# Query-key and indexer products on stacked high and low halves, keys and values projected first

**Profiler page.** One profiled execution on the slowest core, in us unless ns is written; L12 is line 12 of the kernel. 1 busy time (PEld: TensorE's weight loads), 2 busy tenths in 40 slices (PEclk: granted clock), 3 DMA queues, 4 the chain that ended last, 5 costly groups with the idle time before them and its releaser, 6 DMA issues. The chain is left out here.

```text
span 2660.0 us, 30271 instructions
## 1 busy us (share of the span) xinstructions
PE 2380.9 (90%) x10362; PEld 1710.7 (64%) x10362; DVE 2056.5 (77%) x2560; ACT 1471.9 (55%) x1898; POOL 346.2 (13%) x306
## 2 busy tenths in 40 slices
PE   7999596899999999399997999999868999999990
PEld 4444385688888887344444567776567888888870
DVE  5999845799999987528998577773167999999875
ACT  2454641688888886125113344444306888888871
POOL 0888400100000000300111000000001000000002
PEclk9999797899999999699997999999958999999995
DMA  9200012999999997800002000000066999999985
GB/s 315 67 1 11 0 40 107 371 400 399 400 400 399 402 400 274 305 26 1 1 0 79 9 16 9 9 9 1 11 261 230 399 400 401 399 401 400 400 306 197
DMA packets 229091, 548.86 MB, mean 206 GB/s; under 512 B 15161, under 2 KB 31617, under 8 KB 228768
## 3 DMA queue, kind: packets, MB, share of 16 engines
q1 hardware_dynamic: 209840, 495.41, 49.4%
q0 software_dynamic: 13824, 50.34, 5.0%
q10 hardware_dynamic: 5344, 2.03, 0.3%
HBM read 497.42 MB, written 58.20 MB: 209 GB/s over the span
## 5 line engine op out<-in xcount | busy, mean ns | idle before, releaser
L2439 DVE TENSOR_TENSOR m_ring_low<-ring,m_hw 128x1024 fp32r<-128x1024 f32 x384 | 456.4, 1224 | 39.1 <-ACT m_hw L2106 38.0
L1757 DVE TENSOR_TENSOR m_ring_low<-ring,m_hw 128x1024 fp32r<-128x1024 f32 x384 | 455.8, 1223 | 39.2 <-ACT m_hw L1491 38.3
L1491 ACT ACTIVATE m_hw<-ring 128x1024 fp32r<-128x1024 f32 x384 | 399.3, 1059 | 97.1 <-PE ps L93 75.6
L2106 ACT ACTIVATE m_hw<-ring 128x1024 fp32r<-128x1024 f32 x384 | 399.6, 1059 | 90.4 <-PE ps L93 78.6
L91 PE MATMUL ps<-m_hw,m_xhl 128*128 128x512 f32 x1024 | 411.6, 402 | 8.4 <-DVE m_xhl L2455 4.2
L93 PE MATMUL ps<-m_hw,m_xhl 128*128 128x512 f32 x1024 | 406.1, 397 | 0.0
L92 PE MATMUL ps<-m_ring_low,m_xhl 128*128 128x512 f32 x1024 | 405.2, 396 | 0.0
L463 PE MATMUL ps<-c_hnT,ring 128*128 128x512 f32 x512 | 224.4, 599 | 5.0 <-DMA ring<-in_conv_w_in_dram 3.7
L91 PEld LDWEIGHTS ps<-m_hw,m_xhl 128*128 128x128 f32 x1024 | 193.9, 189 | 52.5 <-DVE m_xhl L2455 4.8
L1007 PE MATMUL ps<-ring 128*128 128x512 f32 x512 | 223.4, 593 | 2.4 <-DVE a_score L1213 2.4
L93 PEld LDWEIGHTS ps<-m_hw,m_xhl 128*128 128x128 f32 x1024 | 193.8, 189 | 45.9
(11 more groups left out here) (337 smaller groups left out, 3486.9 us busy)
## 6 DMA issues: line engine op xcount, KB each, us to landing
ring<-in_moe_w_gate_dram SPq DMA_DIRECT2D x64, 2048.0 KB, 16.6
ring<-in_moe_w_up_dram SPq DMA_DIRECT2D x64, 2048.0 KB, 16.8
ring<-in_moe_w_down_dram SPq DMA_DIRECT2D x64, 2048.0 KB, 15.7
y_dram<-m_y SPq DMA_DIRECT2D x32, 512.0 KB, 14.0
y_dram<-m_hr SPq DMA_DIRECT2D x32, 512.0 KB, 14.2
ring<-in_conv_w_in_dram SPq DMA_DIRECT2D x16, 512.0 KB, 7.3
ring<-in_attn_w_in_dram SPq DMA_DIRECT2D x4, 2048.0 KB, 25.7
y_dram<-in_x_dram SPq DMA_DIRECT2D x15, 512.0 KB, 20.8
```

What stands on the lines that cost most here:

```text
L1491: act.activation(hw[:, at % AHEAD, :], src, ACT.Copy).then_inc(high, 1)
L1757: dve.tensor_tensor(lowp(u, q), raw(u, q), hw[:, at % AHEAD, :].bitcast(F32), ALU.subtract).then_inc(low, 1)
L2106: act.activation(hw[:, at % AHEAD, :], src, ACT.Copy).then_inc(high, 1)
L2439: dve.tensor_tensor(lowp(u, q), raw(u, q), hw[:, at % AHEAD, :].bitcast(F32), ALU.subtract).then_inc(low, 1)
```

**Old kernel.**

| | before |
|---|---|
| median of 3 runs | 2650.63 us |
| the profiled execution, its own time | 2662.07 us |
| its span in the trace | 2660.0 us |
| TensorE (PE) busy | 2380.9 us, 90% |
| VectorE (DVE) busy | 2056.5 us, 77% |
| ScalarE (ACT) busy | 1471.9 us, 55% |
| GpSimd (POOL) busy | 346.2 us, 13% |
| granted TensorE clock, mean share of full speed | 0.935 |

**Task.**

```python
def dsa_attention(h, w_in, k_ln_g, k_ln_b, w_out):        # S = D = 1024
    q, k, v, qi, ki, wi = jnp.split(h @ w_in, splits, axis=-1)
    # q: 16 heads of 64; k, v: 4 heads of 64; qi: 8 indexer heads of 64; ki: 64; wi: 8
    ki = layer_norm(ki, k_ln_g, k_ln_b)
    # partial_rope on q, k, qi and ki; wi scaled
    ...
    # for each block of 128 queries:
    dots = jnp.einsum('bthd,bsd->bths', qi_t, ki)
    score = jnp.einsum('bths,bth->bts', jax.nn.relu(dots), wi_t)   # -inf where not admissible
    _, idx = lax.top_k(score, 256)
    # logits = q . k[idx] / 8, softmax over the selected keys, o = p @ v[idx]
    ...
    return out @ w_out
```

**Modification.**

- Indexer dots: the query tile is turned with its high half (float32r) in rows 0 to 63 and the rest, the low half, in rows 64 to 127, one 128-row operand for each head. The keys are held as high and low, each in both halves of the rows. A dot is two float32r products, against the high keys and against the low ones. The queries of tiles 0 and 1, which no dot uses, are not projected.
- Query-key products in the same way: `Q_hl` holds two tiles, `K_high` and `K_low` all keys. ScalarE makes the high halves, GpSimd the low ones, and a DMA moves the low queries to the other 64 rows.
- Keys and values are projected before the queries: those of three tiles in steps among the dots (one step of 8 after every third dot), the other five right after them.
- The dots go round 4 PSUM banks in place of 6. 112 rounds of the search come ahead of the heads in place of 118; the sharing rule spreads the other 80.
- The memsets of the zero rows are gone.

```diff
+        K_high = nc.alloc_sbuf_tensor_at("a_K_high", [P, NKV, S], F32R, offset=nc.sbuf_base - 4 * NKV * S)
...
-        qiT = sb("qiT", [P, IH // 2, S])
-        kiT = V[:, :, :].rearrange("p t c -> p (t c)").rearrange("p (a s) -> p a s", a=2)
+        K_low = sb("K_low", [P, NKV, S], F32R)
+        QI = (T - 2) * P
+        qi_hl = nc.alloc_sbuf_tensor_at("a_qi_hl", [P, IH, QI], F32R, offset=g.h_at)
+        ki_hl = nc.alloc_sbuf_tensor_at("a_ki_hl", [P, 2, S], F32R, offset=g.h_at + 4 * IH * QI)
+        Q_hl = nc.alloc_sbuf_tensor_at("a_Q_hl", [P, 2, 2, KT, P], F32R, offset=g.ring_at + 4 * (KT * S + 3 * CH))
+        q_low = nc.alloc_sbuf_tensor_at("a_q_low", [P, KT, P], F32R, offset=g.ring_at + 4 * KT * S)
...
-        NB = 6
+        NB = 4
...
+        NQI = T - 2
+        KV_STEP, KV_EARLY = 3, 3
...
-        EARLY = 118
+        EARLY = 112
...
+            def shift(i):
+                sp.wait_ge(q_lowed, 2 * i + 2)
+                sp.dma_start(Q_hl[ROWS_OF[1], i % 2, 0, :, :].bitcast(F32), q_low[ROWS_OF[0], :, :].bitcast(F32)).then_inc(q_shifted[i % 2], 16)
+                sp.dma_start(Q_hl[ROWS_OF[0], i % 2, 1, :, :].bitcast(F32), q_low[ROWS_OF[1], :, :].bitcast(F32)).then_inc(q_shifted[i % 2], 16)
             sp.wait_ge(proj_done, T)
             sp.dma_start(w_out, g.dram["attn_w_out"][0].rearrange("(k p) n -> p k n", p=P)).then_inc(wout_loaded, 16)
-            sp.wait_ge(qT_ready, 3 * T)
+            shift(0)
+            shift(1)
+            sp.wait_ge(qT_ready, 2 * T)
...
+                if i >= 2:
+                    shift(i)
...
+            def k_to_low(i):
+                pool.wait_ge(k_high, i + 1)
+                pool.tensor_tensor(K_low[:, :, i * P:(i + 1) * P], ktmp[i % 2], K_high[:, :, i * P:(i + 1) * P].bitcast(F32), ALU.subtract).then_inc(k_low, 1)
...
+            def q_to_low(i):
+                pool.wait_ge(q_high, i + 1)
+                if i >= 1:
+                    pool.wait_ge(q_shifted[(i - 1) % 2], 32 * ((i - 1) // 2 + 1))
+                for a in range(2):
+                    rows = ROWS_OF[a]
+                    pool.tensor_tensor(q_low[rows, :, :], QT[rows, i, :, :], Q_hl[rows, i % 2, a, :, :].bitcast(F32), ALU.subtract).then_inc(q_lowed, 1)
...
+                rotate(qtok[i % 2], H, i, q_roped)
+            pool.wait_ge(q_turned, 2 * T)
+            for i in range(T):
+                q_to_low(i)
...
+            def copy_qi(j):
+                act.wait_ge(qi_turned, j + 1)
...
+                act.activation(qi_hl[:, :, j * P:(j + 1) * P], turned_qi_ps(j), ACT.Copy).then_inc(qi_ready, 1)
...
+            for j in range(NQI):
+                act.wait_ge(qi_done, j + 1)
+                if j >= 2:
+                    act.wait_ge(qi_low, j - 1)
+                act.activation(tokI[j % 2], ps[:, j % 2, :], ACT.Copy).then_inc(qi_copied, 1)
...
+                if j >= 1:
+                    copy_qi(j - 1)
+                act.wait_ge(qi_roped, j + 1)
+                if j >= 2:
+                    act.wait_ge(qi_turned, j - 1)
+                act.activation(tok_hl[:, j % 2, :, 0, :], tokI[j % 2].rearrange("p (n d) -> p n d", d=HD), ACT.Copy).then_inc(qi_high, 1)
+                if j == KI_LAG:
...
+                    act.activation(ki_hl[:, 0, :], ps[:, 6:8, :].rearrange("p b n -> p (b n)"), ACT.Copy).then_inc(ki_high, 1)
+            copy_qi(NQI - 1)
+            def copy_kv(i):
+                act.wait_ge(kv_done, i + 1)
+                if i >= 2:
+                    act.wait_ge(k_turned, i - 1)
+                act.activation(ktok[i % 2].rearrange("p (n a d) -> p n a d", a=2, d=HD),
+                               ps[:, 4 + i % 2, 0:KVC].rearrange("p (n d) -> p n d", d=HD).unsqueeze(2).to_broadcast([P, NKV, 2, HD]), ACT.Copy)
+                act.activation(V[:, i, :], ps[:, 4 + i % 2, KVC:2 * KVC], ACT.Copy).then_inc(kv_copied, 1)
+            def copy_k(i):
+                act.wait_ge(k_turned, i + 1)
+                src = ps[:, 6 + i % 2, :].rearrange("p (c q) -> p c q", q=P)
+                if i >= 2:
+                    act.wait_ge(k_low, i - 1)
+                act.activation(ktmp[i % 2], src, ACT.Copy)
+                act.activation(K_high[:, :, i * P:(i + 1) * P], src, ACT.Copy).then_inc(k_high, 1)
...
                 act.activation(ps[:, n % NB, 0:w], ps[:, n % NB, 0:w], ACT.Relu).then_inc(relu_done, 1)
+                t, at = divmod(n, KT * KV_STEP)
+                if at == 2 and 1 <= t <= KV_EARLY:
+                    copy_kv(t - 1)
+                if at == 8 and 2 <= t < KV_EARLY:
+                    copy_k(t - 2)
+            for i in range(KV_EARLY - 1, T):
+                if i >= KV_EARLY:
+                    copy_kv(i)
+                copy_k(i - 1)
...
+            def q_to_high(i):
+                if i >= 2:
+                    act.wait_ge(qk_done, qk_no[("qk", H * (i - 1) - 1)] + 1)
+                act.wait_ge(qT_ready, 2 * i + 2)
+                act.activation(Q_hl[ROWS_OF[0], i % 2, 0, :, :], QT[ROWS_OF[0], i, :, :], ACT.Copy)
+                act.activation(Q_hl[ROWS_OF[1], i % 2, 1, :, :], QT[ROWS_OF[1], i, :, :], ACT.Copy).then_inc(q_high, 1)
...
                     act.activation(junk[:, :], h[:, i, :], ACT.Square, accum_out=ssum[:, i:i + 1]).then_inc(squared, 1)
+                if s >= H and s < NS - H and s % H == SQ_LAG + 2:
+                    q_to_high(s // H + 1)
...
+            def turn_qi(j):
+                pe.wait_ge(qi_low, j + 1)
+                if j >= 2:
+                    pe.wait_ge(qi_ready, j - 1)
+                for n in range(IH):
+                    last = pe.transpose(turned_qi_ps(j)[:, n, :], tok_hl[:, j % 2, n, :, :].rearrange("p a d -> p (a d)").bitcast(F32), ident[:, :])
...
+            for j in range(NQI):
+                if j >= 2:
+                    pe.wait_ge(qi_copied, j - 1)
+                project(j % 2, w_qi, j + 2, HALF).then_inc(qi_done, 1)
+                if j >= 1:
+                    turn_qi(j - 1)
+                if j == KI_LAG:
...
+            turn_qi(NQI - 1)
+            def project_kv(i, k):
...
+                last = pe.matmul(ps[:, 4 + i % 2, :], hnT[:, k, i * P:(i + 1) * P], w_kv[:, k, :], start=(k == 0), stop=(k == KT - 1))
...
+            def turn_k(i):
+                pe.wait_ge(k_roped, i + 1)
+                if i >= 2:
+                    pe.wait_ge(k_high, i - 1)
+                for c in range(4):
+                    last = pe.transpose(ps[:, 6 + i % 2, c * P:(c + 1) * P], ktok[i % 2][:, c * P:(c + 1) * P], ident[:, :])
+                last.then_inc(k_turned, 1)
+            pe.wait_ge(ki_low, 1)
+            pe.wait_ge(qi_ready, NQI)
+            pe.wait_ge(wq_loaded, 48)
             for n, (i, c, hd) in enumerate(dots):
...
                     pe.wait_ge(dots_used, n - NB + 1)
-                pe.matmul(ps[:, n % NB, 0:w], qiT[:, hd // 2, i * P:(i + 1) * P], kiT[:, hd % 2, c:c + w],
-                          start=True, stop=True).then_inc(dots_done, 1)
-            def turn_qk(i, part):
+                for a in range(2):
+                    last = pe.matmul(ps[:, n % NB, 0:w], qi_hl[:, hd, (i - 2) * P:(i - 1) * P], ki_hl[:, a, c:c + w], start=(a == 0), stop=(a == 1))
+                last.then_inc(dots_done, 1)
+                m = n // KV_STEP
+                if n % KV_STEP == KV_STEP - 1 and m < KT * KV_EARLY:
+                    project_kv(m // KT, m % KT)
+                    if m >= KT and m % KT == KT - 1:
+                        turn_k(m // KT - 1)
+            for i in range(KV_EARLY, T):
+                for k in range(KT):
+                    project_kv(i, k)
+                turn_k(i - 1)
...
                 if i >= 2:
                     pe.wait_ge(q_copied, i - 1)
...
+                b = 2 * (i % 2)
                 project(b, w_q0, i, HALF)
-                project(b + 1, w_q1, i, HALF)
+                project(b + 1, w_q1, i, HALF).then_inc(proj_done, 1)
+                if i == 0:
+                    turn_k(T - 1)
                 if i >= 1:
...
+                    turn_q(i - 1, 0)
+                    turn_q(i - 1, 1)
+            turn_q(T - 1, 0)
+            turn_q(T - 1, 1)
...
                     pe.wait_ge(qk_used, no - 1)
+                if s % H == 0:
+                    pe.wait_ge(q_shifted[i % 2], 32 * (i // 2 + 1))
                 for k0 in range(0, keys(s), HALF):
                     w = min(HALF, keys(s) - k0)
-                    last = pe.matmul(ps[:, 2 * (no % 2) + k0 // HALF, 0:w], QT[:, i, c, :], KT_of[a][:, n, k0:k0 + w],
-                                     start=True, stop=True)
+                    for k_part in (K_high, K_low):
+                        last = pe.matmul(ps[:, 2 * (no % 2) + k0 // HALF, 0:w], Q_hl[:, i % 2, a, c, :], k_part[:, n, k0:k0 + w],
+                                         start=(k_part is K_high), stop=(k_part is K_low))
...
+                dve.wait_ge(qi_high, j + 1)
+                if j >= 2:
+                    dve.wait_ge(qi_turned, j - 1)
```

(90 more changed lines are left out.)

53 lines of the change are left out of this document (21 added, 32 removed).

**Estimate beforehand.** It took three engines to bound the kernel in turns, VectorE nearly full in dots and heads, TensorE during query projection; -10 -2 -11 +13 -13 -10 -3 = -36 us gave 2615 us, range 2588 to 2640.

**Outcome.** Faster: a run takes 0.73% less time than it did.

| | before | after |
|---|---|---|
| median | 2641.03 us, 12 runs | 2622.93 us, 12 runs |
| ratio, with its 95% interval | | 0.9927 (0.9904 to 0.995) |
| span of the profiled execution | 2660.0 us | 2633.1 us |
| granted clock, mean of that execution | 0.935 | 0.925 |

A forecast was written before the change was run, and what follows sets the result against it.

The forecast's parts named there:

- Two tiles less, less a longer way for the halves: Indexer query projection: 16 products of 0.87 us left out, -14 us; more transposes and a hop give back about 4: -10.
- Dots: Indexer dots: they stay bound by VectorE, so their halved products bring only 2 us; freed TensorE takes 24 key-value products.
- Six early rounds fewer: Search ahead of the heads: VectorE's early rounds bound this stage; six fewer of 1.90 us each give -11 us.
- The six rounds among the heads: Heads: the six search rounds taken from the early stage come back here, in the longer tiles, about +13 us.
- Last tile: Last tile of the heads, without search: 32 products of 512 columns, each 0.41 us shorter, -13 us.
- Each output 1 to 2 us earlier: Around the seven output products among the heads: TensorE gets ahead by 1 to 2 us each, -10 us.
- Short first tiles: First tiles of the heads, which are short: a gain of 3 us.
- the price of the heads: All heads: +13 us for the moved rounds, -13 last tile, -10 around the outputs, -3 short first tiles.
- the lower clock, together with late first heads: Heads, strongest way to the other side: first heads 20 us late, TensorE granted a lower clock; about 2665 us, no own chance.
- most of it only lengthens its wait for VectorE: Heads beside the search: query-key products shrink by about 58 us on TensorE, most of which only makes it wait for VectorE.

**Why the prediction was right in its range and wrong in its parts.**

Predicted were 2615 us (2588 to 2640), 36 us faster, with 0.62 for more than 1%. Measured were 2622.93 us, 18 us faster or 0.7%: the direction and the range held, the likeliest class did not, and half of the gain was missing. That the time was missed by 8 us only is in part luck. The forecast was counted from 2650.63 us, the median of three runs, and over twelve runs the kernel before took 2641.03 us; this start was 9.6 us too high and hid half of the 18 us by which the gain was overrated.

**The main cause of the gain is the work left out, not the faster products.** With nothing changed in the kernel before but that the indexer queries of the first two tiles aren't projected, it took 2619.95 us, against 2622.93 us for the whole change; the stage shrank by 15.4 us (92.9 to 77.5), the 16 products of 0.87 us and their transposes. While those queries are projected TensorE never waits (before, it was busy for 40.00 of the 40 us from 1140 us on), so the saving arrives in full. All the rest of the change together, the halves, the reordered keys and values, the moved rounds, brings nothing measurable on top.

Step by step:

- *Two tiles less, less a longer way for the halves: -10 us.* Right: -8.1 us in the pair of traces, and about -10 in others (82.6 to 82.8 against 92.9). The halves' price was read as 4 us and is 5: with halves the stage took 82.6 us, with the same tiles left out and plain operands 77.5.
- *Dots: -2 us.* Wrong: they took 2.2 us more (60.2 to 62.4). VectorE bounds them, and the 24 key-value products fit in beside it.
- *Six early rounds fewer: -11 us.* Right: -12.4 us. TensorE had finished and stood still for 26 of the last 27.8 us.
- *The six rounds among the heads: +13 us.* Right where measured by itself: with plain products the heads grew by 14.2 us.
- *Last tile: -13 us.* Mis-sized: 79.4 to 71.4 us, -8. The prediction counted 32 products, but the first three heads of a tile are begun in the tile before, so 26 fall into this stretch; 26 times 0.41 are 11 us.
- *Each output 1 to 2 us earlier, -10 us in all.* Wrong. VectorE's wait for the eight output products was 114.2 us before and is 116.7 us after. TensorE got no further ahead.
- *Short first tiles: -3 us.* Wrong in sign: the second and third tile grew by 5.8 us each, about 3 of these 11.6 us being one more round in each.

The step that failed is the price of the heads, forecast at -13 us in sum (+13 for the rounds, -26 for the shorter products) and measured at +13.4 in the profiled pair. That pair overstates the miss. The profiled execution of the kernel after is 12.5 us above the median of its runs, and where only the wait ahead of the heads was filled, an execution of 2619.86 us had heads of 475.8 us, +1.3 against before. The runs give the terms:

- The rounds cost 14.2 us, as forecast.
- The shorter products brought 16 us in place of 26. With the plain product put back and all else of the change kept, the heads took 491.8 us, against the 475.8. The times agree: the four shortest runs with the plain product put back and the nine shortest of the kernel after have medians of 2640.7 and 2621.9 us, 18.8 us apart.
- Making and moving the halves cost 6.5 us in the heads, a term that the prediction put at nothing there: with plain products and equal rounds the heads took 491.8 us with this work and 485.3 us without.
- The first two tiles of heads were 3.4 us shorter where only the queries were left out, at a better clock (0.73 and 1.00 against 0.52 and 0.92).

Together 14.2 - 16.0 + 6.5 - 3.4 = +1.3 us. Each term is a difference between single traces, and a tile whose code is the same differed by 5.5 us between two of them.

So the products did help, but with the halves they need, the heads as a whole gained nothing: with the same rounds among the heads as before and all the rest of the change they took 471.6 us, and in the kernel before, less two tiles of queries, 471.1 us. The shorter products take about 58 us off TensorE's work (144 widths of 512 columns at 0.41 us less each). Between these two runs TensorE's busy time fell only from 449.6 to 431.6 us, while it was at 1.2 GHz for 97 us in place of 18. Estimated from these rows, 79 us more at half speed are 40 us of lost work, and 40 and 18 make up the 58. That the load acts on the clock is shown by putting the plain product back with all else of the change kept: 35 us at half clock in place of 106 us. What the lower clock costs in time was not separated; with the wait ahead of the heads filled in both, putting the plain product back in the first three tiles alone raised the clock of the second from 0.78 to 0.96, and its time went from 45.8 to 45.4 us.

What was left to TensorE became waits, and the wait that grew is for ScalarE. The transposes of a head wait until ScalarE has copied the turned tiles of the head before: 10.5 us in the heads of the kernel before, 13.6 us with plain products, no halves and the rounds of the kernel after, 20.9 us with the halves made and the product plain, 31.9 us in the kernel after. ScalarE also makes two more copies for each tile, the high halves. In the second tile TensorE waits for the shifted low halves as well: with plain products at nearly full clock and equal rounds this tile took 45.4 us with the halves and 39.9 us without, and 2.5 of these 5.5 us are that wait. How the rest divides stays open.

The prediction named the lower clock, together with late first heads, as the way to 2665 us. The clock did fall, and the first heads were not late: their halves had landed at 1407.9 us, 17 us before VectorE was done. The clock should have stood in the sum. The prediction says of the shorter products that "most of it only lengthens its wait for VectorE". That the granted clock falls where TensorE waits more (1.00 to 0.91 in the stretches beside the search) was not drawn from it, and the wait that grew is the one for ScalarE.

The Trainium skill says it as a rule ("TensorE: Matmul & The Clock Gate", "What's actually happening"): "the default state is throttled, and activity releases the throttle." The traces agree here: 0.53 while TensorE waited for the early rounds, 0.78 in the second tile with split products, 0.96 with plain ones. They differ in the second MoE of the kernel before, where TensorE was busy for all of the 30 us from 1940 us on and the clock stayed at 0.50; there the measurement decides.

The Trainium skill also warns ("Perfetto Trace Analysis", "Identifying the Most-Contended Engine") that matmul busy time doesn't tell how near TensorE is to its limit. Here the busy time in the heads fell from 455.5 of 474.5 us to 437.3 of 487.9 us, 18 us, while the work fell by about 58 us, since an instruction at half clock is busy for longer (0.67 against 0.42 us for the same 384 columns).

What the split does bring is room for the rounds. Beside plain products moving six rounds cost 6 us (2619.95 to 2626.3 us); beside split ones it gained 5 us (2627.85 to 2622.93 us). The first pair has 4 and 10 runs and overlapping intervals, so its size is less sure than the stages of its traces (-8.6 and +14.2 us).

**What to carry to other kernels.**

Work left out where an engine never waits pays in full. Work made cheaper where that engine waits for others pays in part: here 16 us of 58, and the preparation of the cheaper form took 6.5 of them back in that stage and 5 in another. Before reading stages from one profiled execution, see where its time lies among the runs; here it lay 12.5 us above their median, and its heads hid most of what the products brought. When TensorE's load falls in a stage, read the granted clock of that stage before counting the saving: half the load at half the clock is no gain. And test the plainest part of a change alone, since here it carried all of it.

**What the runs showed of the hardware.**

The second MoE, same code in all kernels, takes either about 720 us or about 739 us. Its start, with the rest of the span below it, first in the trace of the kernel after, then in that of the kernel after with the plain query-key product put back (window, length, busy us of PE, PEld, DVE, ACT, POOL; clock, DMA share, GB/s):

```profile
1912.70:1972.70 60.00, 27.00 (x249) 26.80 (x249) 42.55 (x111) 8.15 (x11) 1.19 (x8) 0.68 0.75 271
1972.70:2633.10 660.40, 586.43 (x2709) 479.40 (x2708) 562.54 (x521) 492.05 (x534) 49.92 (x48) 0.94 0.94 359
```

```profile
1913.90:1992.50 78.60, 45.27 (x253) 45.05 (x253) 42.67 (x112) 8.15 (x11) 1.20 (x8) 0.52 0.62 230
1992.50:2653.10 660.60, 586.40 (x2705) 479.18 (x2704) 562.85 (x521) 491.82 (x534) 49.53 (x48) 0.94 0.93 356
```

After 78.6 us at a clock of 0.52 the second stands where the first stood after 60.0 us at 0.68; from there on the two take the same 660 us. The difference is in the transposes and the many small router products at the start, whose rate hangs on the clock TensorE is granted there: 5.0 us for a tile of tokens in the trace before, 2.6 us in the trace after. In the long form TensorE is busy throughout this work and stays at half clock all the same (two of six rows of the kernel before, 1940 to 1970 us, all alike in TensorE and clock):

```profile
1940.00:1945.00 5.00, 5.00 (x26) 5.00 (x25) 2.58 (x3) 0.00 (x0) 0.00 (x0) 0.50 0.51 210
...
1965.00:1970.00 5.00, 5.00 (x25) 5.00 (x25) 0.97 (x1) 0.00 (x0) 0.00 (x0) 0.50 1.06 391
```

The 12 times of the kernel before fall into two groups about as far apart as the two forms: seven at 2635.7 to 2641.3 and five at 2650.6 to 2657.1 us. After, nine are at 2620.6 to 2625.1 and three at 2629.8 to 2635.7 us, but this is another difference: the profiled one of the three (2635.38 us) has the short second MoE (720.4 us) and long heads (487.9 us). With the rest of its span as traced (2145.2 us), a run of 2621.9 us would have heads of about 475 us; that is an estimate. Of the traces, none with the split product in all heads has the long second MoE, but there are three of them, and that the change keeps it away is not shown. The medians of the lower groups, 2639.6 and 2621.9 us, are 17.7 us apart, so the result does not rest on the mixture; the 26.9 us between the two profiled executions do, 19.1 of them come from there. Why an execution starts that stage at one level or the other was not settled.
